# A hybrid mLSTM and mixture-of-experts encoder layer: the hand-over from the scan to the experts laid anew

## The diff under test

GpSimd adds to `bar` with a plain increment instead of a drain. `router_weights` is called before the loop over the tiles instead of in its first pass. The affinities of the first seven sample tiles are transposed before the eighth's, which has a transpose and a VectorE copy of its own. VectorE does rounds 0 to 2, 3 to 4, 5 to 10, 11, and 12 to 15 at its stations in place of 0, 1 to 3, 4 to 5, 6, 7, and 8 to 15. For the second half of tile 8 and both halves of tile 9, x is added by a TensorE matmul with the identity, and ScalarE copies the sum out of PSUM. The last two tiles' inverse roots start from a square root of ScalarE with one polishing step. ScalarE takes over the copies that make the prompt's list. A wait behind each FIND_INDEX8 is left out. 30 dummy transposes stand behind the lists' instead of 48, and two low parts of weights ahead of the first tokens' instead of three.

```diff
         self.eng.wait_ge(self.sem, self.n)
+    def later(self, ins):
+        ins.then_inc(self.sem, 1)
+        self.n += 1
...
         QUARTERS = SP_ // KD
+        spare_col = d["router"][:, 2, SP_ - 1:SP_]
         mxh = d["mxh"][:, 2:4, SP_:T].rearrange("p s (k t) -> p s k t", k=KD)
...
                 pool.wait_ge(tk_out[s], 16 * (NT // 2))
-            barrier(pool, 1)
+            pool.sem_inc(S["bar"], 1)
+            pool.wait_ge(S["bar"], 5)
...
+            def residual_out(m, h):
+                act.wait_ge(S["x1_done"], 2 * m + h)
+                act.wait_ge(S["o_ps"], 2 * m + h + 1)
+                if h == 0:
+                    act.wait_ge(x1_out[m % 2], 16 * (m // 2))
+                    act.wait_ge(S["sum2"], m - 1)
+                    act.wait_ge(S["tk_scaled"], 1)
+                act.activation(d["x1"][:, m % 2, 512 * h:512 * h + 512], psum[:, 6 + h, :], ACT.Copy
+                               ).then_inc(S["x1_done"], 1)
+            half_width = SS_ // 2
             for k in range(4):
             for n in range(NT + 2):
-                if n == NT + 1:
+                if n == NT:
                     columns_out(n - 2, 1)
                     token_squares(n - 2)
-                    if n <= NT:
-                        columns_out(n - 2, 1)
-                    if n >= NT:
-                        logit_parts(n - 2)
+                if n == NT + 1:
+                    act.wait_ge(S["sum2"], NT)
+                    act.activation(d["ms"][:, :, 1, H:H + 1], d["ms"][:, :, 0, H:H + 1], ACT.Sqrt,
+                                   bias=b["eps1"][:, 0:1]).then_inc(S["rooted"], 1)
+                    columns_out(n - 2, 1)
+                if 2 <= n < NT:
+                    columns_out(n - 2, 1)
+                if n >= NT:
+                    logit_parts(n - 2)
+                if n == NT:
+                    act.activation(spare_col, b["eps1"][:, 0:1], ACT.Sqrt)
+                    residual_out(n - 1, 0)
                 if n < NT:
...
                             out_high(k)
+                if n == NT - 1:
+                    act.wait_ge(S["choiceT_ps"], NS - 1)
+                    for i, w in ((0, half_width), (1, half_width - P)):
+                        act.activation(AFF[HALF2 * i:HALF2 * i + NE, 0:w], psum[0:NE, (0, 4)[i], 0:w], ACT.Copy
+                                       ).then_inc(S["aff_out"], 1)
                 if n >= 2 and not joint(n - 2):
                     columns_out(n - 1, 0)
-                if n == NT - 1:
-                    act.wait_ge(S["choiceT_ps"], 1)
-                    for i in range(NS // 4):
-                        act.activation(AFF[HALF2 * i:HALF2 * i + NE, :], psum[0:NE, (0, 4)[i], :], ACT.Copy
-                                       ).then_inc(S["aff_out"], 1)
                 if n < NT:
                 if n == NT - 1:
+                    residual_out(n - 1, 1)
                     scaled_tokens(LATE)
+                if n == NT:
+                    residual_out(n - 1, 1)
             for m in range(NS, NT):
                 scaled_tokens(m)
+            act.wait_ge(S["choiceT_ps"], NS + 1)
+            act.activation(AFF[PROMPT:SEL, 0:SP_], psum[0:NE, 1, 0:SP_], ACT.Copy).then_inc(S["aff_out"], 1)
             arrive(act)
+            def prompt_list():
+                act.wait_ge(S["topk"], 1)
+                first, gates = GI[PROMPT:SEL, CAPS - CAPP:CAPS], GV[PROMPT:SEL, CAPS - CAPP:CAPS]
+                for j in range(4):
+                    i = act.activation(GIF[PROMPT:SEL, CAPP * j:CAPP * (j + 1)], first, ACT.Copy, scale=4.0,
+                                       bias=float(j))
+                i.then_inc(S["aff_out"], 1)
+                act.activation(GV[PROMPT:SEL, 0:CAPS - CAPP].rearrange("p (a n) -> p a n", n=CAPP),
+                               gates.rearrange("p (a n) -> p a n", a=1).to_broadcast([NE, 3, CAPP]), ACT.Copy
+                               ).then_inc(S["aff_out"], 1)
...
-            for j in range(5):
+            for j in range(4):
                 high(0, 0, 0, j, True)
+            prompt_list()
+            high(0, 0, 0, 4, True)
             for g in range(3):
...
                     ch(dve.max(best, AFF[rows, 0:width]))
-                    ch(dve.max_index(GI[rows, 8 * r:8 * r + 8], best, AFF[rows, 0:width]))
+                    ch.later(dve.max_index(GI[rows, 8 * r:8 * r + 8], best, AFF[rows, 0:width]))
                     if (r + 1) * 8 < count:
...
                 dve.wait_ge(S["sum2"], NT)
-                inverse_root(d["ms"][:, :, 1, H:H + 1], d["ms"][:, :, 0, H:H + 1], d["ms"][:, :, 2, H:H + 1])
+                ch(dve.tensor_scalar(d["ms"][:, :, 2, 0:1], d["ms"][:, :, 0, H:H + 1], EPS, None, ALU.add))
+                dve.wait_ge(S["rooted"], len(BATCHES) + 1)
+                polish(d["ms"][:, :, 1, H:H + 1], d["ms"][:, :, 2, 0:1], d["ms"][:, :, 2, H:H + 1])
...
             ch(dve.memset(AFF[:, :], -1.0))
+            router_weights()
             out_low(4)
                 if n == NT:
-                    choose(both_halves, half, CAPS, 1, 4)
+                    choose(both_halves, half, CAPS, 3, 5)
+                    logit_peak(m)
                 if 1 <= n < NT:
...
                     head_mix(n)
-                if 1 <= n <= NT:
+                if 1 <= n <= NS:
                     residual(n - 1, 0)
+                    residual(n - 1, 0)
                     dve.wait_ge(S["aff_out"], NS // 4)
-                    choose(both_halves, half, CAPS, 0, 1)
-                if n == NT:
-                    logit_peak(m)
-                    choose(both_halves, half, CAPS, 4, 6)
+                    dve.wait_ge(S["choiceT_ps"], NS)
+                    last = slice(half - P, half)
+                    ch(dve.tensor_copy(AFF[HALF2:HALF2 + NE, last], psum[0:NE, 4, last]))
+                    choose(both_halves, half, CAPS, 0, 3)
                 if 2 <= n < NT - 1:
                     tokens_out(m)
-                if 1 <= n <= NT:
+                if 1 <= n <= NS:
                     residual(n - 1, 1)
                     heads_low(n)
-                if n == 1:
-                    router_weights()
                 if n == NT + 1:
-                    choose(both_halves, half, CAPS, 6, 7)
+                    choose(both_halves, half, CAPS, 5, 11)
                     last_roots()
                     logit_bias(m)
-                    choose(both_halves, half, CAPS, 7, 8)
+                    choose(both_halves, half, CAPS, 11, 12)
                     affinities(m - 1)
             arrive(dve)
-            choose(both_halves, half, CAPS, 8, 12)
-            dve.wait_ge(S["choiceT_ps"], 2)
-            ch(dve.tensor_copy(AFF[PROMPT:SEL, 0:SP_], psum[0:NE, 1, 0:SP_]))
+            dve.wait_ge(S["aff_out"], NS // 4 + 1)
             choose(slice(0, SEL), half, CAPS, 12, CAPS // 8)
-            first = GI[PROMPT:SEL, CAPS - CAPP:CAPS]
-            gates = GV[PROMPT:SEL, CAPS - CAPP:CAPS]
-            ch(dve.tensor_copy(GV[PROMPT:SEL, 0:CAPS - CAPP].rearrange("p (a n) -> p a n", n=CAPP),
-                               gates.rearrange("p (a n) -> p a n", a=1).to_broadcast([NE, 3, CAPP])))
-            for j in range(4):
-                dve.tensor_scalar(GIF[PROMPT:SEL, CAPP * j:CAPP * (j + 1)], first, 4.0, float(j), ALU.mult, ALU.add)
+            dve.tensor_copy(GV2[:, :], GV[HALF2:HALF2 + NE, ::-1]).then_inc(S["topk"], 1)
+            dve.wait_ge(S["topk"], 1)
             dve.tensor_copy(GIF[0:NE, :], GI[0:NE, :])
-            dve.tensor_copy(GV2[:, :], GV[HALF2:HALF2 + NE, ::-1])
             ch(dve.tensor_scalar(GI2[:, :], GI[HALF2:HALF2 + NE, ::-1], float(half), None, ALU.add))
...
             dve.wait_ge(S["bar"], 5)
-            dve.wait_ge(S["choiceT_ps"], 3)
+            dve.wait_ge(S["choiceT_ps"], NS + 2)
             dve.tensor_copy(IDX[:, :, :], by_expert(psum[:, 5, 0:2 * PROMPT])).then_inc(S["sel_done"], 1)
-            dve.wait_ge(S["choiceT_ps"], 4)
+            dve.wait_ge(S["choiceT_ps"], NS + 3)
             dve.tensor_copy(GC[:, :, :], by_expert(psum[:, 4, 0:2 * PROMPT])).then_inc(S["sel_done"], 1)
...
             dve.wait_ge(S["idx_cp"], 1)
-            for j in range(3):
+            for j in range(2):
                 low(0, 0, j)
                 tokens_low(0, 0, g, FIRST_BANKS[g])
-            for j in range(3, 5):
+            for j in range(2, 5):
                 low(0, 0, j)
...
                 c = slice(512 * h, 512 * h + 512)
+                with_x = joint(n) and (n, h) != (NS, 0)
                 for k in range(k0, k1):
...
                         mm = pe.matmul(psum[:, 6 + h, :], x, w,
-                                       start=(k == 0 and a == 0), stop=(k == KD - 1 and a == 2))
+                                       start=(k == 0 and a == 0), stop=(k == KD - 1 and a == 2 and not with_x))
                 if k1 == KD:
+                    if with_x:
+                        pe.wait_ge(ld_x[n % 2], 16 * (n // 2 + 1))
```

(46 more changed lines are left out.)

## The computation

```python
def mixer_sublayer(x, norm_g, w_in, conv_w, gate_bias, head_norm_g, w_out):
    ...                                              # conv and mLSTM heads, both directions
    mix = jnp.concatenate([conv_out, mlstm_out], axis=-1)
    return x + jnp.einsum('bse,ed->bsd', mix, w_out)

def expert_choice_sublayer(x, norm_g, w_router, w_gate, w_up, w_down):
    cap = CAPACITY_FACTOR * n_tok // N_EXPERTS       # 2 * tokens // 16
    tokens = rms_norm(x, norm_g).reshape(n_tok, d)
    logits = jnp.einsum('nd,de->ne', tokens, w_router)
    affinity = jax.nn.softmax(logits, axis=-1)
    gate, idx = lax.top_k(affinity.T, cap)
    xe = tokens[idx]
    hid = jax.nn.silu(jnp.einsum('ecd,edf->ecf', xe, w_gate)) * jnp.einsum('ecd,edf->ecf', xe, w_up)
    ye = jnp.einsum('ecf,efd->ecd', hid, w_down) * gate[..., None]
    out = jnp.zeros((n_tok, d)).at[idx.reshape(-1)].add(ye.reshape(-1, d))
    return x + out.reshape(bsz, s, d)
```

## Baseline

| | us |
|---|---|
| median of 3 runs | 1314.3 (1312.56 to 1315.32) |
| profiled execution, its own time | 1317.02 |
| its span | 1315.3 |
| TensorE busy | 1259.4 (96%) |
| VectorE busy | 912.3 (69%) |
| ScalarE busy | 736.8 (56%) |
| GpSimd busy | 322.2 (25%) |
| TensorE's share of the chain that ended last | 89% |

### Its profile

The page is one execution under the profiler, slowest core; times in us unless marked ns, Lnnn a source line. Parts: engine busy times, 40 slices in busy tenths (PEclk is TensorE's granted clock), DMA queues, the critical chain, the costliest instruction groups (busy, mean ns, idle before and its releaser), DMA issues.

```text
span 1315.3 us, 25185 instructions
## 1 busy us (share of the span) xinstructions
PE 1259.4 (96%) x9826; PEld 1032.6 (79%) x9826; DVE 912.3 (69%) x1313; ACT 736.8 (56%) x1066; POOL 322.2 (25%) x316
## 2 busy tenths in 40 slices
PE   7999999999999999759999999999999999999993
PEld 6868987666587888659888988898889888988892
DVE  5463122442577555898889888988898889888975
ACT  6655322123334554346667666766676667666763
POOL 2511321010133331132232313131313131313040
PEclk8999999999999999979999999999999999999997
DMA  8131455251278774269999999999999999999895
GB/s 266 65 117 53 140 166 153 93 165 25 86 236 240 214 211 134 93 225 330 313 303 316 340 315 300 317 337 314 299 316 338 315 301 315 337 316 299 300 365 205
DMA packets 242032, 314.76 MB, mean 239 GB/s; under 512 B 16097, under 2 KB 206049, under 8 KB 241969
## 3 DMA queue, kind: packets, MB, share of 16 engines
q1 hardware_dynamic: 226576, 268.54, 62.1%
q0 software_dynamic: 15392, 45.36, 11.7%
HBM read 274.41 MB, written 39.44 MB: 239 GB/s over the span
## 4 chain that ended last, share of the span: by engine, by line
PE 89%; DVE 4%; ACT 2%; DMA 2%; issue 1%; SPq 0%; POOL 0%; DVEq 0%; ACTq 0%; POOLq 0%
PE psum L2182 22%; PE psum L2048 16%; PE psum L2189 11%; PE psum L2205 8%; PE psum L2030 8%; PE psum L1921 8%; PE psum L2223 4%; PE psum L2214 4%; PE psum L2175 1%; PE psum L1976 1%; DMA woraw<-in_w_out_dram 1%; ACT yt L1203 1%; PE psum L1902 1%; PE psum L1940 1%; PE psum L1981 1%
## 5 line engine op out<-in xcount | busy, mean ns | idle before, releaser
L1769 DVE TENSOR_TENSOR elo<-eraw,ehi 128x2048 bf16<-128x2048 f32 x192 | 433.4, 2284 | 1.0 <-POOLq L815 1.0
L1173 ACT ACTIVATE ehi<-eraw 128x2048 fp32r<-128x2048 f32 x192 | 362.3, 1903 | 26.5 <-PE psum L2223 18.6
L2182 PE MATMUL psum<-xc,ehi 128*128 128x320 f32 x2048 | 330.3, 313 | 2.1 <-DVE xc L1774 2.1
L2182 PEld LDWEIGHTS psum<-xc,ehi 128*128 128x128 f32 x2048 | 302.3, 188 | 3.6 <-DVE xc L1774 2.4
L2189 PE MATMUL psum<-xb,elo 128*128 128x160 bf16 x2048 | 163.9, 233 | 0.0
L1782 DVE TENSOR_REDUCE gu<-psum 128x320 f32<-128x640 f32 x128 | 105.2, 822 | 82.6 <-PE psum L2189 82.3
L2189 PEld LDWEIGHTS psum<-xb,elo 128*128 128x128 bf16 x2048 | 138.5, 98 | 13.1
L2048 PE MATMUL psum<-hn_nar,wnar 128*128 128x512 bf16 (+1 forms) x768 | 144.0, 344 | 0.0
L2205 PE MATMUL psum<-ehi,hc 128*128 128x512 f32 x512 | 132.6, 406 | 0.0
L2048 PEld LDWEIGHTS psum<-hn_nar,wnar 128*128 128x128 bf16 x768 | 72.9, 98 | 63.6 <-issue 4.9
L2205 PEld LDWEIGHTS psum<-ehi,hc 128*128 128x128 f32 x512 | 95.1, 188 | 22.2
(11 more groups left out here) (275 smaller groups left out, 1656.0 us busy)
## 6 DMA issues: line engine op xcount, KB each, us to landing
eraw<-in_w_gate_dram SPq DMA_DIRECT2D x64, 1024.0 KB, 8.9
eraw<-in_w_up_dram SPq DMA_DIRECT2D x64, 1024.0 KB, 8.8
eraw<-in_w_down_dram SPq DMA_DIRECT2D x64, 1024.0 KB, 13.0
wraw<-in_w_in_dram SPq DMA_DIRECT2D x12, 1024.0 KB, 7.5
negm<-negm_d SPq DMA_DIRECT2D x10, 512.0 KB, 6.5
acc_d<-x POOLq DMA_DIRECT2D x10, 512.0 KB, 5.4
tok_d<-tk POOLq DMA_DIRECT2D x10, 512.0 KB, 3.0
v<-v_d SPq DMA_DIRECT2D x18, 256.0 KB, 4.1
```

The lines of the kernel that those rows point to most:

```text
L1173: act.activation(f["ehi"][:, j % RING, :], f["eraw"][:, raw_slot(s, j), :], ACT.Copy).then_inc(S["ehi"], 1)
L1769: dve.tensor_tensor(f["elo"][:, j % RING, :], f["eraw"][:, raw_slot(s, j), :], f["ehi"][:, j % RING, :].bitcast(F32), ALU.subtract).then_i ...
L2182: pe.matmul(o[:, 0:2 * NC], hi[:, k, c], x[:, k, :, :].rearrange("p a t -> p (a t)"), start=(k == 0), stop=False, skip_group_check=True)
```

## On the chip

About level: a run takes 0.24% less time than it did.

The change made the kernel 3.4 us faster: 1310.78 us (median of 8 runs, 1308.65 to 1311.32) against 1314.14 (8 runs, 1311.8 to 1315.32). The ratio is 0.9976, with an interval of 0.9966 to 0.9985. Forecast were 1304 us in a range of 1300 to 1309: the direction held, the size was a third of the forecast, and the time lies above the range. The profiled execution took 1310.79 us with a span of 1309.0.

What follows compares the result with a forecast made beforehand. TensorE was taken to bound the scan and the experts, with one VectorE chain between. The terms 3.2 + 7.4 + 2.0 - 1.3 = 11.3 us were shaded to 10.3, giving 1304 us, range 1300 to 1309.

Steps and rivals of the forecast that it cites:

- Early router weights: First passes: scaling router weights earlier, in VectorE's idle time, saves 1.7 us of TensorE stall and 1.5 of slow matmuls: 3.2 us.
- Shorter list: Hand-over on VectorE, first round to last list step: savings less about 1 us waiting for ScalarE's copy, net 7.4 us.
- The first round: Start of VectorE's rounds: with seven tiles transposed ahead, it need not wait 2.93 us for the copy: 2.5 us.
- The waits left out behind FIND_INDEX8: VectorE's list rounds: leaving out waits saves 0.4 us.
- The three identity matmuls: TensorE at the hand-over: about 0.9 us each in float32, hidden because VectorE wants the results only after round 10.
- First expert: TensorE after the list: fewer dummies and a low part less gain 2.0 us, limited by the gather's landing; 1.3 given back.
- the collision: Gather at the first expert: later token stores push two weight loads onto it, giving back 1.3 us.
- The barrier without a drain gives nothing: GpSimd's barrier: removing the drain gains nothing, as GpSimd was done long before.

## Looking back

### Why the forecast was right in direction and three times too large

The main cause: the start of the first expert was not tied to the list alone, but to the DMA engines. The shorter list brings the gather of the first tokens to 2.7 us behind two 1 MB weight loads that hardly come sooner (12.6 us before the change). Its first tokens are transposed 7.7 us after its issue instead of 5.3, and TensorE, idle for 5.5 us until then, starts the experts at 1.2 GHz. With the two loads held until the tokens had landed, the tokens came after 4.4 us and the kernel took 1305.5 us instead of 1310.8. With two microseconds put back into the list, by VectorE's waits, the kernel was no slower (1309.2 us), and the tokens' transposes began 10.4 us behind the first load's issue, as in the changed kernel (10.5). This costs 5.1 us; a second loss, 2.2 us, lies at the end of the program and goes with the drain that was taken away.

- **Early router weights, 3.2 us: right.** The stall before the router products went from 1.94 to 0.30 us, and the matmuls behind it lost their slow stretch, together 3.0 us. With this part undone alone the kernel took 1313.95 us, 3.2 us more (2.2 by the ratios to the kernel before). The work went into idle time of VectorE and freed the path of TensorE; within that scatter it passed to the end in full.
- **Shorter list, net 7.4 us: right in sum, not in its parts.** The first round came 2.5 us sooner, as forecast, beyond the router's share. From it to the end of the list 6.2 us went. The waits left out behind FIND_INDEX8 were mis-sized: a round takes 2.16 us instead of 2.29, which is 2 us over 16 rounds and not 0.4. Then 1.2 us were lost again where the forecast had nothing: ScalarE, to which the prompt's list was moved, makes it behind the high part of the fourth weight piece, whose load had to land first. Together some 7.5 us. The three identity matmuls (1.02 us each in the trace) stayed hidden, as forecast: from its first round to its twelfth VectorE had no idle time.
- **First expert, 2.0 us gained and 1.3 given back: this step failed.** Instead of 0.7 us of gain there were 5.1 us of loss, from the gather's issue to the third group of 16 products: 2.4 for the gather beside the weights, 0.9 for transposes at half clock, and 1.8 in the first products. The forecast saw the collision, but had the loads pushed back by later token stores and put 1.3 us on it from no row. Counted from a matmul group ahead of the tile loop, which both kernels have, the loads came 1.2 us sooner and the gather 11.0. The 2.0 us of gain did not come either, even without the collision: with the loads held, the stretch from the gather's issue to the third group was 17.2 us, against 16.8 before. There the tokens' transposes began 1.0 us sooner than before, as fewer dummies stood ahead of them, and the slow clock took 1.3 us. The clock had no price in the forecast: with 80 dummies instead of 30, busy until the tokens came, the kernel took 1308.5 us.
- **"The barrier without a drain gives nothing": wrong twice.** With the drain put back into the changed kernel, TensorE waited 9.9 us for it, until 9 us after the last token store had landed; in the kernel before TensorE was released by the list instead (at 581.3), so the drain lay unseen under the longer list. A shorter list brings it to light. But its removal has a price of its own: the stretch behind GpSimd's last issue grows by 2.2 us, and the kernel before without the drain, otherwise unchanged, became slower, 1316.25 us against 1315.16. In the changed kernel the two effects cancel (1310.4 us with the drain, 1310.8 without).

In the sum of the traces: 11.0 us gained when the gather is issued, 5.1 lost at the first expert, 2.2 at the end; 3.7 are left, against 3.4 between the medians. What the drain waits for, and why the end of the program is longer without it, was not tried and stays open.

The Trainium skill ("DMA: Bandwidth & Descriptors", section "Queues, rings and completion order") says that each DMA engine takes turns among the queues that have work, a packet at a time. The trace agrees as far as it goes: the gather on the software queue and the weights on the hardware queue ran side by side, the engines were full (share 1.06 to 1.11), and the gather took 3.4 us longer than with the loads held; the turns themselves are not seen in it. The Trainium skill ("VectorE: DVE Perf Modes", section "The DRAIN you can't avoid") also gives a chain of eight copies in which the waits cost nothing, and says that a next operation that isn't held starts earlier; here the second was seen, with 0.13 us in each round.

### What to carry to other kernels

Before a chain is shortened, ask what its end will then meet: list the transfers that are issued near it and what releases each. If they are not released by the same chain, the distance shrinks by nearly the whole gain (here by 9.8 of 11.0 us), and a gather that ran alone will share the engines; hold back loads that are not needed soon. Dummy matmuls that end before the data come save nothing and can cost the clock, so their number is to be set by the landing of what TensorE waits for. And an operation that was hidden under the chain, such as a drain, has to be measured with the chain at its new length.

### What was not expected of the hardware

- GpSimd's drain lasted 9.07 us beyond the landing of its last store (568.27 to 577.3); in that time the trace shows no work of its own, only the two weight loads of another queue, whose traffic had ended by 576.
- Without that drain in the middle of the program, its end was 2.2 us longer: from GpSimd's last issue to the end of the span 11.4 to 11.5 us in six traces, 9.2 in the two with it.
- TensorE's granted clock fell from 2.4 to 1.2 GHz at about 580.6, in the run with 80 dummies, although it had been busy up to 577.3 and had waited only 2.1 us. Behind a wait as long (2.15 us) the kernel before kept 2.4 GHz.
- A multiplication of the router weights took 1.83 us at 400.8 and 0.23 at 376.7, for the same 128x128 elements. GpSimd ran elementwise multiplications from 399.7 to 402.5 in the first case and nothing in the second; with the router weights put back into the first pass it was 1.83 us again, beside the same work of GpSimd. That GpSimd slowed it was not tried.
